# Expert layer: the gathered rows of every job but the first are turned by four transposing DMAs instead of by TensorE

## The chip, the cores and the metric

The kernel runs on one core of a Trainium2 chip. Time is the device time of one execution in microseconds (us). The engines are TensorE (PE, with its weight loads as PEld), VectorE (DVE), ScalarE (ACT), GpSimd (POOL) and SyncE (SP), which here only issues DMAs.

## The reference, cut to what matters

Two two-layer blocks work on a 256 x 1024 activation in float32: token mixers and dense feed-forward layers, and as the very last layer before the final norm a mixture of experts. Only that expert layer is touched:

```
logits = h @ router                      # 256 tokens, 8 experts
top_v, top_i = top_k(logits, 2); top_w = softmax(top_v)
for e in range(8):
    gate_e = sum(where(top_i == e, top_w, 0))
    out += gate_e * (silu(h @ w1[e]) * (h @ w3[e])) @ w2[e]   # 1024 -> 3584 -> 1024
```

## The kernel before, in words

**Arithmetic.** Every float32 product is made of three matmuls: an operand is rounded to a `hi` part, the rest is `lo`, and hi·hi, lo·hi and hi·lo are added in PSUM. ACT makes `w_hi` from `raw`, DVE makes `w_lo = raw - w_hi`; the same is done for activations (`xhi`/`xlo`, `ghi`/`glo`).

**The weights.** They come as one stream of 1 MB chunks, 128 x 2048 numbers each, in SP's queue (`fetch`), into a ring of `RAW` = 6 buffers, and `HI` = 3 buffers for `w_hi`. A chunk's fetch is issued when PE has used the chunk six before it; ACT converts a chunk (`conv`) when PE has used the one three before it.

**The expert layer.** Its work is a list of jobs, here eight, one expert each with at most 128 gathered tokens. A job has J = 14 blocks of 256 hidden columns and 42 chunks: per block two "up" chunks (`up`, k = 0 to 3 and 4 to 7, 12 matmuls each) and one "down" chunk (`down`, 12 matmuls), in the order that `job_walk` writes out for all engines: up of block j+1, transposes of block j's gated product (`turn`), up of block j+1, down of block j. The last down chunk of a job runs inside the next job, as its second chunk. In this document the chunks of a job are numbered 0 to 41, and those of the next job go on with 42: chunks 39 and 40 are the up halves of block 13, 41 is the down of block 12, 42 and 44 are the up halves of the next job's block 0, 43 is the down of block 13.

**The rows of the next job.** `fetch_rows(e + 1)` on POOL reads the job's list of tokens and gathers their 1024-wide rows into `xg` by an indirect DMA, early in job e. At the end of job e (the `late` place of `job_walk`, behind chunk 40) PE turns `xg` by eight 128 x 128 transposes into two PSUM banks (`next_rows`); ACT rounds these to `xhi` and DVE subtracts to `xlo` (`gathered`), one half of four column blocks at a time. Both engines do this in their instruction order ahead of the conversion of chunk 43. Chunk 42 needs the first half, chunk 44 the second.

**Transposing DMAs.** The feed-forward layers and mixers before the expert layer turn some of their tiles by DMA: POOL splits a float32 tile 128 x 256 into two planes of 16-bit halves (`split_halves`), SP's queue sends `dma_start_transpose`, POOL joins the planes (`join_halves`). In the expert layer there is none of it.

Of the kernel before, what the change touches and what calls it, by code (L numbers as in the profile page):

```python
# [7 lines left out]
F32 = mybir.dt.float32  # L8
# [3 lines left out]
U16 = mybir.dt.uint16  # L12
# [233 lines left out]
def program(nc, a, out, stop=99):  # L246

    ctx = ExitStack()
    with ctx:
# [177 lines left out]
        pulse = sb("pulse", [P, 2], at=u_at + 25568)  # L427
        zero_i = sb("zero_i", [P, JOBS * 16], I32, at=u_at + 25600)
        back = [sb("back0", [P, NT, D], at=g_at + 8192), sb("back1", [P, NT, D], at=g_at + 20480)]
        hnorm = sb("hnorm", [P, NT, D], at=g_at + 20480)  # L430
        jobs_f = sb("jobs_f", [P, 8], at=u_at + 16384)
        jobs_i = sb("jobs_i", [P, 8], I32, at=u_at + 16448)
        if top[0] > base + room:
# [34 lines left out]
        silu_done, ghi_done = sem("silu_done"), sem("gated_hi")  # L468
        planes_out, planes_in = sem("planes_out"), [sem(f"planes_in{t}") for t in range(NT)]
        gturn_ready, glo_done = sem("gated_turned"), sem("gated_lo")  # L470
        route_m, route_e = sem("route_max"), sem("route_exp")
        chosen_ready, routed = sem("chosen_ready"), sem("routed")
        router_rounded, router_split = sem("router_rounded"), sem("router_split")
# [82 lines left out]
        for k in phases:  # L556
# [42 lines left out]
            else:  # L599
                J = FFJ[k[0]]  # L600
                FFB[k] = ffb
                if k[0] == "moe":
                    claim((k, "logits"), X[0])
                    claim((k, "router"), X[0])
                    claim((k, "rank"), X[1])
                    claim((k, "gather"), 2, 3)
                    u0, f0 = list(uses), list(fulls)
                    for j in range(J):
                        claim((k, "U", j), j % 2, streamed=True)
                        if j == J - 1:  # L610
                            claim((k, "next"), 2, 3)
                        claim((k, "T", j), j % 2)
                    claim((k, "D"), X[0], X[1], streamed=True)

                    JU, JF = [m - n for m, n in zip(uses, u0)], [m - n for m, n in zip(fulls, f0)]
                    HALF[k, "last"] = len(HALF) + 1
                    claim((k, "turned"), X[2])
                    for b in (2, 3):
                        uses[b], fulls[b] = uses[b] - 1, fulls[b] - 1
# [163 lines left out]
        def _(sp):  # L783
# [32 lines left out]
            def job(e, expert, before):  # L816
                for o in range(per):
                    fetch(c0 - 1 + o, chunk(before, per - 1) if o == 1 else chunk(expert, max(o - 1, 0)), e, per)

            for n in range(per - 1):  # L820
                fetch(c0 + n, a["wexpert"][0, n])
# [24 lines left out]
        def _(pe):  # L846
# [572 lines left out]
                last.then_inc(w_used, 1)  # L1419

            def expert_job(k, J, e, first, last):
                c0, per = CH[k] - 1, 3 * J

                def up(j, it, c, half):
                    b = j % 2
                    if half == 0:
                        pe.wait_ge(free[b], use((k, "U", j), b) + 2 * it + JU[b] * e)
                    if j == 0:

                        pe.wait_ge(free[2 + half], ev((k, "gather"), 2 + half) + JU[2 + half] * e)  # L1430
                    s, h = (c0 + c) % RAW, (c0 + c) % HI
                    pe.wait_ge(lo_ready, c0 + c + 1 + 6 * it + per * e)
                    for m in range(4):
# [2 lines left out]
                        mm(bank[b][:, :], xlo[:, kt, 0:P], hi[:, h, w], start=False, stop=False)  # L1436
                        last = mm(bank[b][:, :], xhi[:, kt, 0:P], lo[:, s, w], start=False, stop=kt == KT - 1)  # L1437
                    last.then_inc(w_used, 1)

                def next_rows():  # L1440

                    pe.wait_ge(xg_in, 16 * e + 16)
                    for i in range(2):
                        b = 2 + i
                        pe.wait_ge(free[b], use((k, "next"), b) + JU[b] * e)
                        for m in range(4):
                            last = tr(bank[b][:, m * P:m * P + P], xg[:, (4 * i + m) * P:(4 * i + m + 1) * P])
# [15 lines left out]
                def down(j, it, c):  # L1463
                    if j == 0:
                        for b in (X[0], X[1]):
# [2 lines left out]
                              between=(lambda: turn_block(J - 1, 0)) if last and j == J - 2 else lambda: None)  # L1468

                job_walk(pe, J, first, last, lambda j, it, c: up(j, it, c, 0), turn, lambda j, it, c: up(j, it, c, 1), down,  # L1470
                         lambda: None, next_rows)

            pe.wait_ge(ident_loaded, 16)
            for k, ready in zip(phases, XREADY):
# [43 lines left out]
        def _(act):  # L1518
# [366 lines left out]
            def gathered(k, e):  # L1885

                for i in range(2):
                    b = 2 + i
                    act.wait_ge(full[b], fl((k, "gather"), b) + JF[b] * e)
# [14 lines left out]
            def expert_job(k, J, e, first, last):  # L1904
# [17 lines left out]
                    if j == 0 and not first:  # L1922
                        rows_done(k, J, 1, e, halves=(1,))

                job_walk(act, J, first, last, lambda j, it, c: conv(c0 + c + 2, it, e, per), turn, up_done, down, lambda: None, lambda: gathered(k, e + 1))

            def rotation():

# [62 lines left out]
        def _(dve):  # L1991
# [572 lines left out]
            def pick_last(k, e):  # L2564
# [47 lines left out]
            def expert_job(k, J, e, first, last):  # L2612
# [28 lines left out]
                def turn(j, it):  # L2641
# [2 lines left out]
                                    ghi[:, :, j % 2, :].bitcast(F32), ALU.subtract).then_inc(free[j % 2], 1)  # L2644

                job_walk(dve, J, first, last, lambda j, it, c: conv(c0 + c + 2, it, e, per), turn, up_done, down,
                         lambda: return_tables() if first else None, lambda: gathered(k, e + 1), after)

            def route(k):

# [180 lines left out]
        def _(pool):  # L2831
# [151 lines left out]
            def expert_jobs(k):  # L2983
# [19 lines left out]
                def job(e, first, last):  # L3003
# [7 lines left out]
                    if last:  # L3011
                        G.tensor_tensor(pulse[:, 1:2], pulse[:, 0:1], pulse[:, 0:1], ALU.add).then_inc(pulsed, 1)
                    else:
                        if not first:
                            for b in (2, 3):
# [98 lines left out]
```

## Time and profile before

| | us |
|---|---|
| median of 3 runs (lowest, highest) | 2463.35 (2463.17, 2463.86) |
| profiled execution | 2463.62 |
| its span, first to last instruction | 2462.0 |
| PE busy in the span | 2443.0 (99%) |
| DVE / ACT / POOL busy | 1825.6 / 1525.6 / 369.9 |

The profiled execution lies 0.3 us above the median, so that what is worked out from it holds for the median. The granted TensorE clock is 0.999 of 2.4 GHz over the span. The expert jobs follow each other about every 119 us between 1495 and 2450 us of the span. A line of the timeline is start, duration, engine, source line, operation, tiles and count, with the idle time before it and what ended that in brackets. Matmuls are pipelined: each is busy for about 0.39 us, while they start every 0.23 us.

### The profile page before, as it was taken

Reading aid. Unit: us, or ns where it says so; the run is one execution under the profiler, and the core shown is the slowest. Engines: PE = TensorE matmul, PEld = TensorE weight load, DVE = VectorE, ACT = ScalarE, POOL = GpSimd, SP = SyncE. Lnnn points to the kernel's source line nnn. Section 1 sums busy time; section 2 is a strip of 40 time slices with the busy share of each in tenths; the row PEclk is TensorE's granted clock in tenths of the full one; section 3 lists DMA queues with packets and bytes.
Section 4 is the critical chain, followed back from the end, with each engine's and each line's share of the span. In section 5 each row is a group of like instructions: output and inputs, shape, how many; then the busy total and the mean of one; then the engine's idle time right before and its main releaser. Section 6 shows DMA issues by size and latency. Waiting matters only on the chain.

```text
span 2462.0 us, 31798 instructions
## 1 busy us (share of the span) xinstructions
PE 2443.0 (99%) x11518; PEld 1998.5 (81%) x11518; DVE 1825.6 (74%) x1841; ACT 1525.6 (62%) x1587; POOL 369.9 (15%) x383
## 2 busy tenths in 40 slices
PE   8999999999999999999999999999999999999998
PEld 7888888888888887888888887888888888888887
DVE  6788655668765555665555768988889889988998
ACT  6665544656554455555445556777777777777776
POOL 0522111043022123112104113000000000000011
PEclk9999999999999999999999999999999999999999
DMA  6565566556556676556656557999999999999996
GB/s 259 182 187 172 185 216 205 173 172 191 172 177 215 210 216 197 184 172 208 216 188 203 180 183 303 375 378 378 387 373 386 375 386 373 385 370 391 366 401 270
DMA packets 158429, 650.02 MB, mean 264 GB/s; under 512 B 77950, under 2 KB 78326, under 8 KB 83585
## 3 DMA queue, kind: packets, MB, share of 16 engines
q1 hardware_dynamic: 153328, 632.90, 72.2%
q0 software_dynamic: 4720, 15.57, 1.7%
q8 instruction: 58, 0.95, 0.2%
q10 hardware_dynamic: 288, 0.33, 0.0%
q14 instruction: 35, 0.28, 0.0%
HBM read 625.00 MB, written 7.48 MB: 257 GB/s over the span
## 4 chain that ended last, share of the span: by engine, by line
PE 99%; DMA 0%; ACT 0%; issue 0%; DVE 0%; ACTq 0%; SPq 0%; DVEq 0%
PE bank L869 14%; PE bank L871 13%; PE bank L870 13%; PE bank L1437 8%; PE bank L1435 8%; PE bank L1436 8%; PE bank L1408 4%; PE bank L1410 4%; PE bank L1409 4%; PE bank L884 4%; PE bank L886 4%; PE bank L885 4%; PE bank L851 3%; PE bank L949 1%; PE bank L1251 1%; PE bank L1253 1%
## 5 line engine op out<-in xcount | busy, mean ns | idle before, releaser
L2006 DVE TENSOR_TENSOR w_lo<-raw,w_hi 128x2048 fp32r<-128x2048 f32 x583 | 1346.3, 2311 | 416.5 <-ACT w_hi L1528 402.6
L1528 ACT ACTIVATE w_hi<-raw 128x2048 fp32r<-128x2048 f32 (+1 forms) x588 | 1119.9, 1906 | 320.2 <-PE bank L886 117.3
L869 PE MATMUL bank<-w_hi,xhi 128*128 128x512 f32 x1456 | 576.8, 396 | 1.1 <-issue 0.4
L870 PE MATMUL bank<-w_hi,xlo 128*128 128x512 f32 x1456 | 567.6, 390 | 0.0
L871 PE MATMUL bank<-w_lo,xhi 128*128 128x512 f32 x1456 | 567.5, 390 | 0.0
L1435 PE MATMUL bank<-w_hi,xhi 128*128 128x512 f32 x896 | 358.5, 400 | 0.7 <-issue 0.7
L1437 PE MATMUL bank<-w_lo,xhi 128*128 128x512 f32 x896 | 350.0, 391 | 0.0
L1436 PE MATMUL bank<-w_hi,xlo 128*128 128x512 f32 x896 | 349.5, 390 | 0.0
L869 PEld LDWEIGHTS bank<-w_hi,xhi 128*128 128x128 f32 x1456 | 273.5, 188 | 66.9 <-issue 7.0
L871 PEld LDWEIGHTS bank<-w_lo,xhi 128*128 128x128 f32 x1456 | 273.5, 188 | 58.1
L870 PEld LDWEIGHTS bank<-w_hi,xlo 128*128 128x128 f32 x1456 | 273.8, 188 | 54.3
L1437 PEld LDWEIGHTS bank<-w_lo,xhi 128*128 128x128 f32 x896 | 168.2, 188 | 35.5
L1435 PEld LDWEIGHTS bank<-w_hi,xhi 128*128 128x128 f32 x896 | 168.3, 188 | 32.8 <-issue 1.1
L1436 PEld LDWEIGHTS bank<-w_hi,xlo 128*128 128x128 f32 x896 | 168.6, 188 | 31.5
L1408 PE MATMUL bank<-w_hi,ghi 128*128 128x512 f32 x448 | 175.2, 391 | 0.1
L1410 PE MATMUL bank<-w_lo,ghi 128*128 128x512 f32 x448 | 174.4, 389 | 0.0
L1409 PE MATMUL bank<-w_hi,glo 128*128 128x512 f32 x448 | 174.3, 389 | 0.0
L3008 POOL DMA_DIRECT2D expert_rows<-y x7 | 4.1, 584 | 742.9 <-ACT y L1528 742.9
L1528 ACT ACTIVATE ghi<-bank 128x256 fp32r<-128x256 f32 x118 | 45.0, 384 | 108.6 <-PE bank L851 108.6
L884 PE MATMUL bank<-w_hi,ghi 128*128 128x512 f32 x264 | 103.5, 392 | 0.0
L886 PE MATMUL bank<-w_lo,ghi 128*128 128x512 f32 x264 | 102.8, 389 | 0.0
L885 PE MATMUL bank<-w_hi,glo 128*128 128x512 f32 x264 | 102.7, 389 | 0.0
(398 smaller groups left out, 2550.5 us busy)
## 6 DMA issues: line engine op xcount, KB each, us to landing
raw<-in_wexpert SPq DMA_DIRECT2D x336, 1024.0 KB, 5.1
raw<-in_wdense SPq DMA_DIRECT2D x248, 1024.0 KB, 4.9
expert_rows<-y POOLq DMA_DIRECT2D x7, 512.0 KB, 4.7
planes_t<-planes SPq DMA_TRANSPOSE x124, 3.2
expert_rows<-back POOLq DMA_DIRECT2D x3, 512.0 KB, 4.2
x<-in_x SPq DMA_DIRECT2D x2, 512.0 KB, 5.0
raw<-in_wdense SPq DMA_DIRECT2D x4, 256.0 KB, 6.2
biasT<-bias_rows POOLq DMA_DIRECT2D x1, 1024.0 KB, 6.7
```

The lines of the kernel that those rows point to most:

```text
L869: mm(bank[banks[t]][:, :], xhi[:, k0 + k, tok], wh, start=start and k == 0, stop=False)
L870: mm(bank[banks[t]][:, :], xlo[:, k0 + k, tok], wh, start=False, stop=False)
L871: last = mm(bank[banks[t]][:, :], xhi[:, k0 + k, tok], wl, start=False, stop=stop and k == 3)
L884: mm(b, xh, hi[:, h, o:o + 512], start=first and k == 0, stop=False)
L1408: mm(dst, ghi[:, m, j % 2, :], hi[:, h, w], start=first, stop=False)
L1409: mm(dst, glo[:, m, j % 2, :], hi[:, h, w], start=False, stop=False)
L1410: return mm(dst, ghi[:, m, j % 2, :], lo[:, s, w], start=False, stop=final)
L1435: mm(bank[b][:, :], xhi[:, kt, 0:P], hi[:, h, w], start=kt == 0, stop=False)
L1436: mm(bank[b][:, :], xlo[:, kt, 0:P], hi[:, h, w], start=False, stop=False)
L1437: last = mm(bank[b][:, :], xhi[:, kt, 0:P], lo[:, s, w], start=False, stop=kt == KT - 1)
L1528: return nc.scalar.activation(dst, src, f, **kw)
L2006: V.tensor_tensor(lo[:, c % RAW, :], raw[:, c % RAW, :], hi[:, c % HI, :].bitcast(F32), ALU.subtract).then_inc(lo_ready, 1)
```

## The change

For every job but the first, PE's eight transposes go. Instead POOL, once `xg` has arrived, splits it into four pairs of planes (`row_planes`, four copies); SP's queue sends four transposing DMAs, two behind the fetch of the next job's first chunk (42) and two behind that of chunk 43; POOL waits for all four, then joins them with four copies into `xturned`; and ACT and DVE take `xhi` and `xlo` from `xturned` in SBUF, at the same places of their order as before (`next_rows`). PE waits for `rows_split` (DVE's `xlo`) where it waited for the banks, and at the first half of block 12 for `row_planes_out`, so that the planes are written before SP is let on to the transposing DMAs. The first job is as it was.

```diff
@@ block.sync, job(e, expert, before)
                 for o in range(per):
                     fetch(c0 - 1 + o, chunk(before, per - 1) if o == 1 else chunk(expert, max(o - 1, 0)), e, per)
+                    if o < 2:
+                        for i in (2 * o, 2 * o + 1):
+                            sp.dma_start_transpose(row_planes_t[:, i], row_planes[:, i, :]).then_inc(row_planes_in[i], 16)
@@ block.tensor, expert_job
+                    if j == J - 2 and half == 0 and not final:
+                        pe.wait_ge(row_planes_out, 4 * e + 8)
                     if j == 0:
-                        pe.wait_ge(free[2 + half], ev((k, "gather"), 2 + half) + JU[2 + half] * e)
+                        if first:
+                            pe.wait_ge(free[2 + half], ev((k, "gather"), 2 + half))
+                        else:
+                            pe.wait_ge(rows_split, 2 * e + half + 1)
...
-                def next_rows():
-                    pe.wait_ge(xg_in, 16 * e + 16)
-                    for i in range(2):
-                        b = 2 + i
-                        pe.wait_ge(free[b], use((k, "next"), b) + JU[b] * e)
-                        for m in range(4):
-                            last = tr(bank[b][:, m * P:m * P + P], xg[:, (4 * i + m) * P:(4 * i + m + 1) * P])
-                        last.then_inc(full[b], 1)
@@ block.scalar
+            def next_rows(e):
+                for i in range(2):
+                    act.wait_ge(rows_turned, 4 * e + 2 * i + 2)
+                    go(xhi[:, 4 * i:4 * i + 4, 0:P], xturned[:, 4 * i:4 * i + 4, :], ACT.Copy).then_inc(gather_hi, 1)
@@ block.vector
+            def next_rows(e, first):
+                for i in range(2):
+                    rows = slice(4 * i, 4 * i + 4)
+                    dve.wait_ge(gather_hi, 2 * e + i + 3)
+                    V.tensor_tensor(xlo[:, rows, 0:P], xturned[:, rows, :], xhi[:, rows, 0:P].bitcast(F32), ALU.subtract).then_inc(rows_split, 3 if first and i == 0 else 1)
@@ block.gpsimd, job(e, first, last), not last
-                        if not first:
-                            for b in (2, 3):
-                                pool.wait_ge(full[b], fl((k, "next"), b) + JF[b] * (e - 1))
-                        fetch_rows(e + 1)
+                        ...
+                        fetch_rows(e + 1)
+                        pool.wait_ge(xg_in, 16 * e + 16)
+                        G.tensor_tensor(pulse[:, 2:3], pulse[:, 0:1], pulse[:, 0:1], ALU.add)
+                        for i in range(4):
+                            G.tensor_copy(row_planes[:, i, :].rearrange("p (h n) -> p h n", h=2),
+                                          xg[:, i * FB:i * FB + FB].bitcast(U16).rearrange("p (n h) -> p h n", h=2)).then_inc(row_planes_out, 5 if first and i == 0 else 1)
+                        if not first:
+                            pool.wait_ge(rows_split, 2 * e + 2)
+                            G.tensor_tensor(pulse[:, 3:4], pulse[:, 0:1], pulse[:, 0:1], ALU.add)
+                        for i in range(4):
+                            pool.wait_ge(row_planes_in[i], 16 * e + 16)
+                            G.tensor_tensor(pulse[:, 4 + i:5 + i], pulse[:, 0:1], pulse[:, 0:1], ALU.add)
+                        for i in range(4):
+                            G.tensor_copy(xturned[:, 2 * i:2 * i + 2, :].rearrange("p m n -> p (m n)").bitcast(U16).rearrange("p (m n h) -> p m n h", m=2, h=2),
+                                          row_planes_t[:, i].rearrange("p (h m) n -> p m n h", h=2)).then_inc(rows_turned, 1)
```

SP's queue at the head of its loop over jobs, before: two fetches (of chunks 42 and 43), with the register work for the wait between them.

```order
L824 ISA
L796 ISA
L796 DMA raw<-in_wexpert 128x2048
L795 REGISTER_ALU
L796 ISA
L796 DMA raw<-in_wexpert 128x2048
```

The same place now:

```order
L828 ISA
L797 ISA
L797 DMA raw<-in_wexpert 128x2048
L822 DMA_TRANSPOSE row_planes_t<-row_planes 128x4x128 x2
L796 REGISTER_ALU
L797 ISA
L797 DMA raw<-in_wexpert 128x2048
L822 DMA_TRANSPOSE row_planes_t<-row_planes 128x4x128 x2
```

Two transposing DMAs stand behind each of the two fetches, ahead of the fetch of the chunk that follows.

PE at the end of a job in its loop, before: the last matmuls of chunk 40, the transposes of the rows, the first matmul of chunk 41.

```order
L1436 MATMUL bank<-w_hi,xlo 128x512
L1437 MATMUL bank<-w_lo,xhi 128x512
L1442 ISA
L851 MATMUL bank<-ident_t,xg 128x128 x8
L1401 REGISTER_ALU
L1404 REGISTER_ALU
L1408 MATMUL bank<-w_hi,ghi 128x512
```

The same place now:

```order
L1445 MATMUL bank<-w_hi,xlo 128x512
L1446 MATMUL bank<-w_lo,xhi 128x512
L1405 REGISTER_ALU
L1408 REGISTER_ALU
L1412 MATMUL bank<-w_hi,ghi 128x512
```

The eight transposes and the wait ahead of them are gone; nothing else moved on PE there.

POOL's loop over jobs, before: the finished rows `y` go out, the list of the next job comes in, the rows are gathered.

```order
L3008 DMA expert_rows<-y 128x1024
L3009 REGISTER_ALU
L3016 REGISTER_ALU
L2998 ISA
L2998 DMA slot_i<-slot_rows 128x1
L3000 TENSOR_TENSOR pulse<-pulse 128x1
L3001 DMA xg<-normal_rows,slot_i 128x1024
```

The end of the loop now, from the gather on:

```order
L3013 DMA xg<-normal_rows,slot_i 128x1024
L3031 REGISTER_ALU
L3032 TENSOR_TENSOR pulse<-pulse 128x1
L3034 COPY row_planes<-xg 128x512 x4
L3037 ISA
L3038 TENSOR_TENSOR pulse<-pulse 128x1
L3041 TENSOR_TENSOR pulse<-pulse 128x1 x4
L3043 COPY xturned<-row_planes_t 128x512 x4
```

Four copies into planes, a `pulse` (an addition of one column) behind each wait, and only behind the fourth of these the four copies that join; POOL's loop ends with them, where it ended with the gather.

## Rows read from the trace of the kernel before

**Rows 1.** Busy time by stretch, one expert job. Busy (count), granted clock, DMA share, GB/s.

```profile
1853.00:1972.00 119.00, 119.00 (x546) 98.22 (x545) 106.98 (x73) 90.74 (x76) 2.60 (x4) 1.00 0.97 380
```

**Rows 2.** Groups by line and form, the expert layer: busy us, mean ns, idle.

```profile
L851 PE MATMUL bank<-ident_t,xg 128*128 128x128 f32 x56 | 7.2, 272 | 0.0
```

**Rows 3.** Timeline of PE at the end of the second job.

```profile
1733.63 0.39 PE L1437 MATMUL bank<-w_lo,xhi 128*128 128x512 f32 x1
...
1733.86 1.03 PE L851 MATMUL bank<-ident_t,xg 128*128 128x128 f32 x8
...
1735.20 0.39 PE L1410 MATMUL bank<-w_lo,ghi 128*128 128x512 f32 x1
...
1735.43 0.39 PE L1408 MATMUL bank<-w_hi,ghi 128*128 128x512 f32 x1
...
1737.61 0.48 PE L1435 MATMUL bank<-w_hi,xhi 128*128 128x512 f32 x1
...
1740.43 0.39 PE L1408 MATMUL bank<-w_hi,ghi 128*128 128x512 f32 x1
```

**Rows 4.** Timeline of ACT at the same place.

```profile
1734.06 0.38 ACT L1528 ACTIVATE silu<-bank 128x256 f32<-128x256 f32 x1 [0.55 <-PE bank L1437]
...
1734.50 1.09 ACT L1528 ACTIVATE xhi<-bank 128x512 fp32r<-128x512 f32 x2
...
1735.47 1.92 ACT L1528 ACTIVATE w_hi<-raw 128x2048 fp32r<-128x2048 f32 x1
```

**Rows 5.** Timeline of DVE at the same place.

```profile
1730.33 2.29 DVE L2006 TENSOR_TENSOR w_lo<-raw,w_hi 128x2048 fp32r<-128x2048 f32 x1 [0.16 <-ACT w_hi L1528]
...
1733.54 2.29 DVE L2006 TENSOR_TENSOR w_lo<-raw,w_hi 128x2048 fp32r<-128x2048 f32 x1 [0.59 <-ACT w_hi L1528]
...
1736.08 1.28 DVE L2579 TENSOR_TENSOR xlo<-bank,xhi 128x512 fp32r<-128x512 f32 x2
...
1737.42 2.29 DVE L2006 TENSOR_TENSOR w_lo<-raw,w_hi 128x2048 fp32r<-128x2048 f32 x1
...
1739.62 0.42 DVE L2643 TENSOR_TENSOR glo<-bank,ghi 128x256 fp32r<-128x256 f32 x1
```

**Rows 6.** Fetch of chunk 43 there: timeline of SP, and its line's time to landing.

```profile
1725.81 0.33 SPq L796 DMA_DIRECT2D raw<-in_wexpert  x1
...
DMA to landing us min/median/max: 4.8/4.8/4.8
```

**Rows 7.** A mixer's fetch and the two transposing DMAs behind it, each line's own view.

```profile
L796 SPq DMA_DIRECT2D raw<-in_wdense x1: 327/327/327, 1349.5 to 1349.5; - x1
...
DMA to landing us min/median/max: 5.4/5.4/5.4
...
L810 SPq DMA_TRANSPOSE planes_t<-planes x2: 1194/1229/1264, 1350.1 to 1351.3; - x2
...
DMA to landing us min/median/max: 4.8/5.1/5.4
```

**Rows 8.** The joining copies' line, and one beside DVE: timelines of POOL and DVE.

```profile
L2858 POOL COPY gturn<-planes_t x60: 664/672/1981, 289.8 to 1260.8; 128x512 uint16<-128x512 uint16 x60
...
1346.85 2.63 POOL L2858 COPY P2m<-planes_t 128x512 uint16<-128x512 uint16 x1 [0.71 <-DMA planes_t<-planes]
...
1346.65 2.29 DVE L2006 TENSOR_TENSOR w_lo<-raw,w_hi 128x2048 fp32r<-128x2048 f32 x1 [0.93 <-ACT w_hi L1528]
```

**Rows 9.** Two copies of POOL with a DVE operation that comes between: both timelines.

```profile
1126.50 3.23 POOL L2851 COPY planes<-gprod 128x512 uint16<-128x512 uint16 x2 [5.04 <-DVE gprod L2542]
...
1126.75 2.51 DVE L2006 TENSOR_TENSOR w_lo<-raw,w_hi 128x2048 fp32r<-128x2048 f32 x1
```

**Rows 10.** DMA: a feed-forward stretch, the transposing DMAs in it, ACT's wait in the jobs.

```profile
287.00:470.00 183.00, 182.81 (x827) 150.43 (x825) 99.03 (x89) 86.20 (x96) 29.13 (x42) 1.00 0.63 200
...
L810 SPq DMA_TRANSPOSE planes_t<-planes x20: 1191/1202/1343, 287.3 to 428.1; - x20
...
ACT w_hi L1528 <- DMA raw<-in_wexpert: 0.8, 1, 0.8
```

More of the change, by code:

```diff
@@ L426, in program @@
         slot_i = sb("slot_i", [P, 1], I32, at=u_at + 25568 - 32)
-        pulse = sb("pulse", [P, 2], at=u_at + 25568)
+        pulse = sb("pulse", [P, 8], at=u_at + 25568)
         zero_i = sb("zero_i", [P, JOBS * 16], I32, at=u_at + 25600)
@@ L430, in program @@
         hnorm = sb("hnorm", [P, NT, D], at=g_at + 20480)
+        row_planes = sb("row_planes", [P, 4, 2 * FB], U16, at=g_at)
+        row_planes_t = sb("row_planes_t", [P, 4, 4, P], U16, at=g_at + 4096)
+        xturned = sb("xturned", [P, KT, P], at=g_at + 28672)
         jobs_f = sb("jobs_f", [P, 8], at=u_at + 16384)
@@ L470, in program @@
         gturn_ready, glo_done = sem("gated_turned"), sem("gated_lo")
+        row_planes_out, row_planes_in = sem("row_planes_out"), [sem(f"row_planes_in{i}") for i in range(4)]
+        rows_turned, rows_split = sem("rows_turned"), sem("rows_split")
         route_m, route_e = sem("route_max"), sem("route_exp")
@@ L609, in program @@
                         claim((k, "U", j), j % 2, streamed=True)
-                        if j == J - 1:
-                            claim((k, "next"), 2, 3)
                         claim((k, "T", j), j % 2)
@@ L617, in program @@
                     claim((k, "turned"), X[2])
-                    for b in (2, 3):
-                        uses[b], fulls[b] = uses[b] - 1, fulls[b] - 1
                     claim((k, "scatter"), X[3], 2, 3, X[2])
@@ L1421, in expert_job @@
             def expert_job(k, J, e, first, last):
-                c0, per = CH[k] - 1, 3 * J
+                c0, per, final = CH[k] - 1, 3 * J, last
                 def up(j, it, c, half):
@@ L1470, in expert_job @@
                 job_walk(pe, J, first, last, lambda j, it, c: up(j, it, c, 0), turn, lambda j, it, c: up(j, it, c, 1), down,
-                         lambda: None, next_rows)
+                         lambda: None, lambda: None)
             pe.wait_ge(ident_loaded, 16)
@@ L1888, in gathered @@
                     b = 2 + i
-                    act.wait_ge(full[b], fl((k, "gather"), b) + JF[b] * e)
+                    act.wait_ge(full[b], fl((k, "gather"), b))
                     go(xhi[:, 4 * i:4 * i + 4, 0:P], bank[b][:, :].rearrange("p (m n) -> p m n", m=4), ACT.Copy).then_inc(gather_hi, 1)
+            def next_rows(e):
+                for i in range(2):
+                    act.wait_ge(rows_turned, 4 * e + 2 * i + 2)
+                    go(xhi[:, 4 * i:4 * i + 4, 0:P], xturned[:, 4 * i:4 * i + 4, :], ACT.Copy).then_inc(gather_hi, 1)
             def rows_done(k, J, o, e, by_half=False, halves=(0, 1)):
@@ L1923, in turn @@
                         rows_done(k, J, 1, e, halves=(1,))
-                job_walk(act, J, first, last, lambda j, it, c: conv(c0 + c + 2, it, e, per), turn, up_done, down, lambda: None, lambda: gathered(k, e + 1))
+                job_walk(act, J, first, last, lambda j, it, c: conv(c0 + c + 2, it, e, per), turn, up_done, down, lambda: None, lambda: next_rows(e))
             def rotation():
@@ L2646, in expert_job @@
                 job_walk(dve, J, first, last, lambda j, it, c: conv(c0 + c + 2, it, e, per), turn, up_done, down,
-                         lambda: return_tables() if first else None, lambda: gathered(k, e + 1), after)
+                         lambda: return_tables() if first else None, lambda: next_rows(e, first), after)
             def route(k):
@@ L3013, in job @@
                     else:
-                        if not first:
-                            for b in (2, 3):
-                                pool.wait_ge(full[b], fl((k, "next"), b) + JF[b] * (e - 1))
-                        fetch_rows(e + 1)
+                        if first:
+                            pool.wait_ge(full[3], fl((k, "gather"), 3))
+                        else:
+                            pool.wait_ge(row_planes_out, 4 * e + 4)
+                        fetch_rows(e + 1)
[4 more added lines that the diff above has]
+                                          xg[:, i * FB:i * FB + FB].bitcast(U16).rearrange("p (n h) -> p h n", h=2)).then_inc(row_planes_out, 5 if first and i == 0 else 1)
+                        if not first:
+                            pool.wait_ge(rows_split, 2 * e + 2)
[6 more added lines that the diff above has]
+                                          row_planes_t[:, i].rearrange("p (h m) n -> p m n h", h=2)).then_inc(rows_turned, 1)
                 nj = each_job(pool, job)
```

## The prediction

> **What bounds the kernel now.** I read the busy time by stretch first. In an expert job PE is busy for 119.00 of 119.00 us, at a granted clock of 1.00 (the 2.4 GHz level), DVE for 106.98, ACT for 90.74 and POOL for 2.60 [rows 1]. So PE bounds the layer; a change pays only by what it takes off PE, as long as nothing else comes late, and DVE with 12 us free per job is the next engine. Then I read the groups by line: the transposes of the gathered rows are 56, eight at each of seven job ends [rows 2]. Then the timelines of PE, ACT and DVE at one such end, from chunk 40 to chunk 43; the other ends look the same, about 119 us apart. There the reader is to see that two engines are nearly tight at once. DVE runs from 1733.54 to 1740.04 with hardly a gap: `w_lo` of chunk 42, the gated product, the two `xlo`, `w_lo` of chunk 43, `glo` of block 13 [rows 5]. PE starts chunk 43, which needs that `glo`, at 1740.43 [rows 3], 0.39 us later.
>
> **What is removed.** The last matmul of chunk 40 starts at 1733.63, the fourth of chunk 41 at 1735.43; matmuls start every 0.23 us (1735.20 to 1735.43), so without the transposes the fourth would start at 1733.63 + 4 x 0.23 = 1734.55 [rows 3]. They cost 0.88 us of PE at each end, 6.2 us for seven. But ACT began `xhi` at 1734.50, right behind the silu that ended at 1734.44 [rows 4]: the transposes held up neither ACT nor DVE, and without them `glo` is ready at 1740.04 as before. PE would come to chunk 43 at 1740.43 - 0.88 = 1739.55 and wait until about 1740.1. So the removal is worth some 0.35 us per end, 2.4 us in all, even if the new path is in time.
>
> **What is added, off the path.** The four splitting copies stand early in a job, right behind the gather. One takes 0.67 us by the joining copies' line [rows 8]; DVE's 12 us free per job [rows 1] cover what four of them can hold it up, 2.7 us. Without that cover it would be 2.7 us per job. PE's new wait for `row_planes_out` stands at chunk 36 of 42, long after these copies: nothing. On SP two transposing DMAs take 1.19 to 1.26 us each to issue [rows 7], 2.5 us, and fit between two fetches that follow PE's chunks (119 / 42 = 2.8 us).
>
> **What is added, on the path.** The joined rows must be there when ACT wants them, at 1734.45 and, for the second half, 1735.05.
>
> *Landing.* Chunk 43's fetch is issued at 1725.81 and lands 4.8 us later, at 1730.6 [rows 6]. A mixer's fetch, issued at 1349.5, landed at 1354.9; the two transposing DMAs behind it, issued at 1350.1 and 1351.3, landed 5.4 and 4.8 us after their issue, at about 1355.5 and 1356.1 [rows 7]. So each lands 0.6 us after what is ahead of it in the queue. Two of them ahead of chunk 43 push it to 1731.8, and two behind it land at 1732.4 and 1733.0. Bounds: the last is issued at 1725.81 + 0.33 + 1.2 = 1727.4 and lands after 4.8 us at best, 1732.2 (no push); with 5.4 us and the push of 1.2 us it is 1734.0. No row shows a transposing DMA in a queue as full as this one; I take 1733.0.
>
> *Joining beside DVE.* A POOL copy that began 0.2 us into a `w_lo` operation took 2.63 us in place of 0.67: it ended at 1349.48, 0.54 us after that operation's end at 1348.94 [rows 8]. So a copy makes no headway while DVE subtracts two SBUF tiles. Of two copies started at 1126.50 with a `w_lo` wanting to run from 1126.75, the pair took 3.23 us, and the DVE operation 2.51 in place of 2.29 [rows 9]: it waited out the first copy and then went ahead of the second. The Trainium skill says the same in "SBUF — State Buffer", section "SBUF: two separate sides": VectorE with two SBUF inputs and a GpSimd instruction that reads SBUF take one port pair in turn, whole instructions long. By it the new `xlo`, whose two inputs both lie in SBUF, is locked out as well; no row shows that case, and the sum doesn't use it.
>
> *The sum at one end.* DVE is free of such an operation from 1730.33 + 2.29 = 1732.62 to 1733.54 [rows 5]. All four waits precede the first copy, so this begins at 1733.1 (0.1 for the `pulse`, which no row shows alone) and ends at 1733.8; `w_lo` of chunk 42 waits for it and runs to 1736.1; the second copy ends 0.54 later, 1736.6, the third and fourth at 1737.3 and 1738.0. ACT's `xhi` of the second half (1.09 / 2 = 0.55, I take 0.6) ends at 1738.6, its conversion of chunk 43 (1.92) [rows 4] at 1740.5, DVE's `w_lo` of it (2.29) at 1742.8, `glo` 0.33 after that (1739.71 to 1740.04) [rows 5] at 1743.1; PE starts chunk 43 at 1743.2 in place of 1740.43. That is 2.8 us later per end, with the removed transposes already in it. PE shows it as two gaps, since chunk 42 needs the first half of `xlo` as well. Behind chunk 43 the order is as before and PE binds again, so nothing is won back. Seven ends: 19.4 us. 2463.6 + 19.4 = **2483 us**, 0.8% slower; the median of the runs is 0.3 us lower than the profiled execution and gives the same. By the bounds of the landing: at 1732.2 the first copy still is the only one ahead of chunk 42's `w_lo`, which it then doesn't delay, +2.5 us per end (2481); from 1733.5 on, all four copies come behind it (1735.83), the last at 1738.6, +3.4 (2487). With what the copies' and `xhi`'s times can add, this case spans 2478 to 2490.
>
> **Rivals.**
> - *The new path is in time or nearly so: no change.* For: POOL has 116 of 119 us free. Against: rows 8. It takes copies that are not held up by DVE and a last landing by 1732.3: four copies (2.7 us) then end at 1735.05, and the 0.35 us per end is gained, 2463.6 - 2.4 = 2461. With the landing at 1733.0 and copies that DVE doesn't hold up the last ends at 1735.8, 0.75 us behind ACT's 1735.05; 0.75 - 0.35 = +0.4 per end, 2466. If DVE also ran ahead more than rows 5 show, PE's whole 6.2 us: 2457.
> - *POOL keeps the pair through its four copies.* Then they end at 1735.8, `w_lo` of chunk 42 at 1738.1, the gated product and both `xlo` 1.6 us later (1735.83 to 1737.36 in rows 5 takes 1.5) at 1739.7, `w_lo` of chunk 43 at 1742.0, PE's chunk 43 at 1742.4: +2.0 per end, 2478. Against: rows 9, where DVE came between.
> - *The transposing DMAs land late, in a queue that is nearly full.* From a landing at L after 1735.8 the end costs L + 0.1 + 2.7 + 0.6 + 1.92 + 2.29 + 0.33 + 0.15 - 1740.43, so +5.6 at L = 1738 and 2503 in all. For: the DMA share is 0.97 at 380 GB/s [rows 1]. The feed-forward stretch has 0.63 at 200 GB/s [rows 10]; at rows 1's ratio 200 GB/s would be 0.51, and 0.12 x 183 us over 20 transposing DMAs is 1.1 us of all DMA engines each, 4.4 us per job against 0.03 x 119 = 3.6 spare. Against: ACT waited for weights once, 0.8 us, in all the jobs [rows 10], and a PE gap of 2.7 us at each end gives the queue more than the 0.8 that it lacks. The Trainium skill ("DMA: Bandwidth & Descriptors", section "Bandwidth") puts HBM's limit per core at about 358 GB/s; the 380 of this trace is above it, so here I go by the trace. By that limit the queue would have no room at all and the job grow by the 4.4 us, an estimate from that page's figure.
>
> **How the numbers follow.** The forecast has 0.62; POOL keeping the pair, or another sum between 2468 and 2478, 0.15; late landing, 2490 to 2510, 0.12; in time, 0.08, and with PE's whole gain 0.03. A measurement of this kernel tells 0.2%, 4.9 us, from no change. Faster by more than that (below 2458.4) is the last case alone, 0.03; within it 0.08; slower 0.89. The range leaves out the cases without a stall and the far end of the late landing: 2469 to 2497; the forecast's own is 2478 to 2490.
>
> **What would show it.** Right: no `ident_t,xg` transposes; at each of seven job ends two PE gaps of together 3 to 4 us, ahead of chunks 42 and 43, released by DVE's `xlo` and `glo`; ACT idle for 2 to 3.5 us ahead of its two `xhi`, waiting for POOL; the joining copies broken up around chunk 42's `w_lo`, the one behind it showing over 2 us; the last transposing DMA landing near 1733.0 on the scale above. Wrong: ACT finding `xturned` ready; PE gaps in mid-job or waits of ACT for `raw`, which would put the loss into the weights' queue; a granted clock below 1.00 in the jobs.

## The result and the profile after

| | before | after |
|---|---|---|
| median of 4 runs (lowest, highest), us | 2463.32 (2463.17, 2463.86) | 2484.39 (2483.24, 2484.69) |
| span of the profiled execution, us | 2462.0 | 2482.9 |
| granted TensorE clock over the span | 0.999 | 0.998 |

The changed kernel takes 1.0084 times as long, 95% interval 1.0072 to 1.0096: 21 us more. The forecast was 2483 us with a range of 2469 to 2497.

The busy time by stretch, after: from the second job end to the third; the end of the fourth job, in which PE waits; two stretches of 3.4 us behind it. Columns as in [rows 1].

```profile
1739.00:1860.40 121.40, 118.40 (x534) 96.98 (x533) 107.36 (x72) 90.27 (x74) 20.19 (x19) 1.00 0.98 376
1985.60:1988.60 3.00, 0.45 (x2) 0.02 (x1) 2.75 (x3) 3.00 (x4) 0.00 (x0) 1.00 0.95 352
1989.70:1993.10 3.40, 3.40 (x10) 2.62 (x9) 3.17 (x2) 0.00 (x0) 0.00 (x0) 0.50 0.19 80
1993.20:1996.60 3.40, 3.40 (x16) 2.81 (x16) 1.44 (x1) 3.02 (x4) 0.00 (x0) 1.00 0.60 202
```

A job now takes 121.4 us in place of about 119 [rows 1], and 3.0 us of it PE is not busy. The third row shows something that the forecast has no term for: the granted clock at 0.50 (1.2 GHz), with 10 matmuls in 3.40 us where the next stretch has 16.

The timelines at the second job end, the place of [rows 3 to 5]. Everything here lies 2.57 us later than before, since the first end has already cost that: the silu of 1734.06 [rows 4] stands at 1736.63. PE first (matmuls of the same chunk left out):

```profile
1739.15 0.38 PE L855 MATMUL bank<-ident_t,gprod 128*128 128x128 f32 x2
1740.97 0.49 PE L1444 MATMUL bank<-w_hi,xhi 128*128 128x512 f32 x1 [1.43 <-DVE xlo L2584]
...
1745.56 0.49 PE L1412 MATMUL bank<-w_hi,ghi 128*128 128x512 f32 x1 [1.56 <-DVE glo L2655]
```

Two gaps that were not there: 1.43 us ahead of chunk 42, for `xlo`, and 1.56 us ahead of chunk 43, for `glo`. Then POOL, and the joining copies' line in that stretch (least, median, longest in ns):

```profile
1735.12 0.20 POOL L3041 TENSOR_TENSOR pulse<-pulse 128x1 f32<-128x1 f32 x1 [2.18 <-DMA row_planes_t<-row_planes]
1735.60 0.20 POOL L3041 TENSOR_TENSOR pulse<-pulse 128x1 f32<-128x1 f32 x1 [0.28 <-DMA row_planes_t<-row_planes]
1735.72 4.57 POOL L3043 COPY xturned<-row_planes_t 128x512 uint16<-128x512 uint16 x4
...
L3043 POOL COPY xturned<-row_planes_t x4: 662/666/2743, 1735.7 to 1739.6; 128x512 uint16<-128x512 uint16 x4
```

DVE and ACT:

```profile
1736.11 2.44 DVE L2011 TENSOR_TENSOR w_lo<-raw,w_hi 128x2048 fp32r<-128x2048 f32 x1 [0.59 <-ACT w_hi L1527]
1738.46 0.41 DVE L2649 TENSOR_TENSOR gprod<-bank,silu 128x256 f32<-128x256 f32 x1
1739.77 1.07 DVE L2584 TENSOR_TENSOR xlo<-xturned,xhi 128x512 fp32r<-128x512 f32 x1 [0.89 <-ACT xhi L1527]
1740.99 0.69 DVE L2584 TENSOR_TENSOR xlo<-xturned,xhi 128x512 fp32r<-128x512 f32 x1 [0.15 <-ACT xhi L1527]
1742.79 2.29 DVE L2011 TENSOR_TENSOR w_lo<-raw,w_hi 128x2048 fp32r<-128x2048 f32 x1 [1.12 <-ACT w_hi L1527]
1745.00 0.42 DVE L2655 TENSOR_TENSOR glo<-bank,ghi 128x256 fp32r<-128x256 f32 x1
```

```profile
1736.63 0.39 ACT L1527 ACTIVATE silu<-bank 128x256 f32<-128x256 f32 x1 [0.56 <-PE bank L1446]
1739.11 0.63 ACT L1527 ACTIVATE xhi<-xturned 128x512 fp32r<-128x512 f32 x1 [2.09 <-POOL xturned L3043]
1740.32 0.63 ACT L1527 ACTIVATE xhi<-xturned 128x512 fp32r<-128x512 f32 x1 [0.59 <-POOL xturned L3043]
1740.86 1.90 ACT L1527 ACTIVATE w_hi<-raw 128x2048 fp32r<-128x2048 f32 x1
```

Read together: the last transposing DMA has landed when the fourth pulse starts (1735.60); the first copy runs from 1735.72; `w_lo` of chunk 42 comes 0.39 us into it and goes next; the second copy takes 2.74 us, until 0.5 after the end of that `w_lo`; two more follow at 0.66. Only then ACT makes its second `xhi`, and the conversion of chunk 43, `w_lo` and `glo` stand in a row behind it.

The waits from 1600 to 2470 us, all seven job ends among them, by engine and line (us in total, times, longest):

```profile
ACT xhi L1527 <- POOL xturned L3043: 19.2, 13, 2.8
PEld bank L1412 <- DVE w_lo L2011: 14.8, 7, 3.0
PE bank L1412 <- DVE glo L2655: 11.9, 7, 2.6
...
PE bank L1444 <- DVE xlo L2584: 9.9, 7, 1.7
...
ACT w_hi L1527 <- DMA raw<-in_wexpert: 1.8, 2, 1.2
```

PE's two gaps are there seven times each, 11.9 and 9.9 us. ACT's waits for weights came to 1.8 us in all (0.8 before, [rows 10]), so the weights' queue is not where most of the time went.

**The sum.** The period is the time from the start of one job's chunk 43 to the start of the next one's. It was 118.64 us before. Four of the six periods are now 121.3 to 121.4 us, so an end costs 2.7 us. The third is 121.65, since the blocks of that job take 8.44 us in place of 8.41 (more on this at e5). The fourth, 123.05, holds the slow clock, some 1.45 us, and two blocks that are 0.25 us longer together, where the longer of ACT's two waits for weights (1.16 us) falls in with POOL's splitting copies. On the spans, the first end is reached 2.5 us later, the six periods add 10.9 + 3.0 + 4.4 us, and the rest behind the last end 0.15: 20.9 us, the whole difference between them.

### The profile page after: what moved, and what is told of

It reads as the page before. It is cut to its first block, busy times and chain, and to the rows that moved or that the text cites. A ratio compares the mean times of both kernels' runs of the same rounds, so it can differ in the third digit from the quotient of the medians.

```text
span 2482.9 us, 31820 instructions
## 1 busy us (share of the span) xinstructions
PE 2442.1 (98%) x11462; PEld 1992.5 (80%) x11462; DVE 1831.6 (74%) x1841; ACT 1524.2 (61%) x1587; POOL 481.6 (19%) x480
## 4 chain that ended last, share of the span: by engine, by line
PE 90%; DMA 3%; POOL 2%; issue 1%; SPq 1%; ACT 1%; DVE 1%; ACTq 0%; DVEq 0%; POOLq 0%
PE bank L873 13%; PE bank L874 13%; PE bank L875 13%; PE bank L1446 7%; PE bank L1444 7%; PE bank L1445 7%; PE bank L1412 4%; PE bank L888 4%; PE bank L890 4%; PE bank L889 4%; PE bank L1414 4%; PE bank L1413 4%; PE bank L855 2%; DMA row_planes_t<-row_planes 2%; POOL xturned L3043 1%
## 5 line engine op out<-in xcount | busy, mean ns | idle before, releaser
L1412 PE MATMUL bank<-w_hi,ghi 128*128 128x512 f32 x448 | 176.0, 393 | 12.1 <-DVE glo L2655 12.1
L1414 PE MATMUL bank<-w_lo,ghi 128*128 128x512 f32 x448 | 175.2, 391 | 0.0
L1413 PE MATMUL bank<-w_hi,glo 128*128 128x512 f32 x448 | 175.0, 391 | 0.0
L2863 POOL COPY planes<-gprod 128x512 uint16<-128x512 uint16 x60 | 41.4, 720 | 386.5 <-DVE gprod L2547 386.5
L2981 POOL TENSOR_TENSOR u<-u,gates 128x512 f32<-128x512 f32 x32 | 61.1, 1941 | 261.7 <-DVE gates L2459 261.7
L1412 PEld LDWEIGHTS bank<-w_hi,ghi 128*128 128x128 f32 x448 | 84.4, 188 | 33.5 <-DVE w_lo L2011 14.8
L3041 POOL TENSOR_TENSOR pulse<-pulse 128x1 f32<-128x1 f32 x28 | 13.8, 505 | 496.8 <-DMA row_planes_t<-row_planes 496.8
```

Source lines behind the costliest of these rows:

```text
L1412: mm(dst, ghi[:, m, j % 2, :], hi[:, h, w], start=first, stop=False)
L1413: mm(dst, glo[:, m, j % 2, :], hi[:, h, w], start=False, stop=False)
L1414: return mm(dst, ghi[:, m, j % 2, :], lo[:, s, w], start=False, stop=final)
```

## The experiments

The theory: joining copies of POOL and `w_lo` of DVE take turns at SBUF, whole instructions long, and as all four copies start only behind the last landing, one full `w_lo` comes between them. Rivals: the landing itself is late; the weights' queue suffers from the transposing DMAs; the removal of PE's work is worth something else than thought. Kernel before in these runs: 2463.63 us, in the last three 2463.66.

**e1: the removal alone.** No turning of the rows at all: `xhi` and `xlo` come from a constant tile, the gathered rows aren't used.

```diff
-                        for i in (2 * o, 2 * o + 1):
-                            sp.dma_start_transpose(row_planes_t[:, i], row_planes[:, i, :]).then_inc(row_planes_in[i], 16)
...
+                            G.memset(xturned[:, :, :], 0.5).then_inc(rows_turned, 64)
...
-                            G.tensor_copy(row_planes[:, i, :].rearrange("p (h n) -> p h n", h=2),
...
-                            G.tensor_copy(xturned[:, 2 * i:2 * i + 2, :].rearrange("p m n -> p (m n)").bitcast(U16).rearrange("p (m n h) -> p m n h", m=2, h=2),
```

> The removal alone: PE's eight transposes per job end are gone, and nothing is put in their place (no planes, no transposing DMAs, no joining; xhi and xlo of every job but the first come from a constant tile, so the turned rows are left out of the result). PE keeps a wait for the gather in its place at chunk 36. My theory: DVE's chain (w_lo of chunk 42, two xlo, w_lo of chunk 43, glo of block 13) binds at once, so only 0.35 us per end is gained, 2463.3 - 2.4 = 2461 us (2460 to 2462.5). Rival, PE alone binds there: all of 0.88 us per end, 2457 us.

Measured 2462.48 us (2461.74 to 2465.16), ratio 0.9999 [0.9990, 1.0008]; the period is 118.41, 0.23 less than before. Waits of PE at the ends:

```profile
PEld bank L1409 <- DVE w_lo L2008: 3.1, 6, 0.6
...
PE bank L1441 <- DVE xlo L2581: 1.2, 1, 1.2
```

The 1.2 us stand at the first end; at each of the others PE waits some 0.2 us. Taking 0.88 us of PE away per end buys 0.23; most of the rest turns into a wait for DVE. Even a turning that cost nothing could not have made this kernel measurably faster at this place.

**e2: without the joining copies.** The splitting copies, the transposing DMAs and their waits stay; the fourth pulse stands for the copies, and `xturned` is a constant tile.

```diff
+                            last_pulse = G.tensor_tensor(pulse[:, 4 + i:5 + i], pulse[:, 0:1], pulse[:, 0:1], ALU.add)
+                        last_pulse.then_inc(rows_turned, 4)
-                            G.tensor_copy(xturned[:, 2 * i:2 * i + 2, :].rearrange("p m n -> p (m n)").bitcast(U16).rearrange("p (m n h) -> p m n h", m=2, h=2),
-                                          row_planes_t[:, i].rearrange("p (h m) n -> p m n h", h=2)).then_inc(rows_turned, 1)
```

> The changed kernel without the four joining copies: POOL still splits the rows, SP still sends the four transposing DMAs, POOL still waits for all four; the last pulse releases ACT, and xturned is a constant tile (the joining is left out of the result). My theory, the loss is in joining beside DVE: the last landing is just in time for ACT, so 2461 to 2464 us. Rival, the transposing DMAs themselves (late landing, SP's issue, weights pushed back): most of the loss stays, 2475 us or more. Rival, the splitting copies in mid-job hold DVE up: 2465 to 2470 us.

Measured 2465.12 us (2462.34 to 2468.53), ratio 1.0008 [0.9999, 1.0017], period 118.75: a little above what was expected, and 19 us below the changed kernel. The joining copies are the loss. What is left, 1.5 us against before, is not clear of noise, and it touches the range of the rival that has the splitting copies hold DVE up. But the profile puts it elsewhere: PE's waits at the ends are as short as in e1 (0.2 us each behind the first), and the 0.34 us that the period is longer are in mid-job, where every block takes 8.44 us in place of 8.41. The changed kernel has the same splitting copies and, in most jobs, 8.41 (see e5).

**e3: memsets in their place.** POOL writes the same four quarters and reads nothing; `xturned` is constant.

```diff
-                            G.tensor_copy(xturned[:, 2 * i:2 * i + 2, :].rearrange("p m n -> p (m n)").bitcast(U16).rearrange("p (m n h) -> p m n h", m=2, h=2),
-                                          row_planes_t[:, i].rearrange("p (h m) n -> p m n h", h=2)).then_inc(rows_turned, 1)
+                            G.memset(xturned[:, 2 * i:2 * i + 2, :].rearrange("p m n -> p (m n)").bitcast(U16), 16128).then_inc(rows_turned, 1)
```

> The changed kernel with each of the four joining copies replaced by a memset of the same piece of xturned, so that POOL does four operations at that place which write but read no SBUF (the joining is left out of the result). My theory, a POOL operation that reads SBUF is kept out while DVE subtracts two SBUF tiles: memsets of some 0.3 to 0.6 us are not, PE comes 0 to 0.5 us per end later than without any, 2462 to 2466 us, and none of them shows over 1 us. Rival, any POOL operation is kept out: 2480 us or more, with one memset at each end over 2 us. Rival, it is one more step in a row that costs, whatever it is: about 2475 us.

Measured 2467.12 us (2464.35 to 2469.29), ratio 1.0013 [1.0004, 1.0022]. Line view of the memsets; POOL and DVE at the second end:

```profile
L3043 POOL MEMSET xturned<- x28: 517/521/527, 1615.1 to 2328.7; 128x512 uint16 x28
...
1733.60 1.92 POOL L3043 MEMSET xturned<- 128x512 uint16 x4
...
1734.40 2.29 DVE L2011 TENSOR_TENSOR w_lo<-raw,w_hi 128x2048 fp32r<-128x2048 f32 x1 [0.59 <-ACT w_hi L1527]
```

Same place, same number of instructions, same bytes written; four take 1.92 us with a `w_lo` running beside the last two of them, and neither side is held up. At the third end all four (1852.72 to 1854.64) lie inside a `w_lo` (1852.79 to 1855.08) and take the same 1.92 us. It is the reading that takes turns. The executions of this kernel lie between 2464 and 2469 us and the profiled one (2464.65) is among the lowest; the trace doesn't show what the others add.

**e4: the whole change, earlier.** The computation is complete. The transposing DMAs go behind the fetches of chunks 30 to 33, one each, and the joining copies follow in mid-job; PE waits for the planes at block 8.

```diff
+            SENT = (30, 31, 32, 33)
...
+                    if o in SENT and send:
+                        send_rows(e, o)
...
-                    if j == J - 2 and half == 0 and not final:
+                    if j == 8 and half == 0 and not final:
                         pe.wait_ge(row_planes_out, 4 * e + 8)
```

> The whole change, but the four transposing DMAs go behind the fetches of chunks 30, 31, 32 and 33 of the job before, one each, and POOL joins in mid-job (PE waits for the planes at chunk 24 in place of 36, with its loop over blocks run out into straight code from there on so that it can). My theory: the rows are in xturned about ten chunks before ACT wants them, the broken-up copies lie in DVE's free time, and what is left is the removal's gain: 2461 to 2464 us. Rival, four more DMAs in a queue that is nearly full cost their time wherever they stand: 2468 us or more, with ACT waiting for raw. Rival, POOL's copies cost DVE, and so PE, as much in mid-job: 2480 us.

Measured 2463.23 us (2462.54 to 2466.58), ratio 1.0000 [0.9991, 1.0009], period 118.41. The joining copies at one end, and their line over all:

```profile
1708.10 4.57 POOL L3059 COPY xturned<-row_planes_t 128x512 uint16<-128x512 uint16 x4
...
L3059 POOL COPY xturned<-row_planes_t x28: 657/676/2746, 1586.5 to 2302.3; 128x512 uint16<-128x512 uint16 x28
```

The copies are held up just as long as in the changed kernel (4.57 us for four), and PE loses nothing by it, because nobody waits for them there. The loss is one of place. At one of the places ACT did wait for weights (1.09, 0.69 and 0.30 us), and that period is 118.98; the other five are 118.4. The time is that of before within the noise, as e1 says it must be.

**e5: earlier, and one half of the rows later on DVE.** e4, and besides the second half of `xhi` and `xlo` comes behind `glo` of block 13 instead of ahead of chunk 43's conversion.

```diff
-                job_walk(act, J, first, last, lambda j, it, c: conv(c0 + c + 2, it, e, per), turn, up_done, down, lambda: None, lambda: next_rows(e))
+                job_walk(act, J, first, last, lambda j, it, c: conv(c0 + c + 2, it, e, per), turn, up_done, down, lambda: None, lambda: next_rows(e, (0,)), later=lambda: next_rows(e, (1,)))
```

> The whole change with the transposing DMAs sent ten chunks earlier (as in the run before it), and besides ACT and DVE take the second half of xhi and xlo behind glo of block 13 instead of ahead of chunk 43's conversion. The computation is complete. Theory (with the joining copies out of the way, only the chain lo42, gated product, xlo, lo43, glo of DVE keeps PE from winning the 0.88 us per end that its eight transposes took): 0.6 us less per end than with the early sending alone, period of a job 117.8 us, 2458 to 2460. Rival (the half moved is only late in the next place: it stands ahead of chunk 44's w_lo, which PE needs 2.8 us after chunk 43): the gap moves from chunk 43 to chunk 44, period still 118.3 to 118.5, 2462 to 2464.

Measured 2462.94 us (2460.71 to 2463.64), ratio 0.9996 [0.9987, 1.0005], period 118.3. The time is the rival's, but not by its mechanism: behind the first end, where PE waits 1.18 us ahead of chunk 42, no gap of PE at an end is longer than 0.13 us, ahead of chunk 44 neither. What the ends gave is gone in mid-job, where a block takes 8.44 us (a down chunk begins at 2234.09, the next at 2242.53) in place of 8.41 (2242.93 to 2251.34 before), at a granted clock of 1.00. PE, DVE and ACT show no wait that accounts for it, and the DMA share doesn't either: it is 1.00 to 1.02 there, but 1.00 in e3 too, whose blocks take 8.41.

These longer blocks don't come from this edit. A job has them from end to end or not at all, bar a few blocks: all jobs in the profiles of e2 and e5, the first and the fourth in the changed kernel (in the fourth down chunks begin at 1911.95, 1920.39 and 1928.82), the first three in e7, none in the kernel before, e1, e3, e4 and e6. Thirteen blocks of 0.03 us in seven jobs would be 2.7 us, an estimate; that is about the step between executions of one kernel here (e1: 2461.7 to 2462.5 and 2464.3 to 2465.2), and one execution of e5 took 2460.71. So the ends did give part of what the theory says, some 0.4 us each over e4 (118.41 less 118.33, and 0.32 of longer blocks put back), and whether that reaches the time is not settled. The cause of the longer blocks stays open.

**e6: each joining copy behind its own landing.** The changed kernel with one line less.

```diff
                         for i in range(4):
                             pool.wait_ge(row_planes_in[i], 16 * e + 16)
                             G.tensor_tensor(pulse[:, 4 + i:5 + i], pulse[:, 0:1], pulse[:, 0:1], ALU.add)
-                        for i in range(4):
                             G.tensor_copy(xturned[:, 2 * i:2 * i + 2, :].rearrange("p m n -> p (m n)").bitcast(U16).rearrange("p (m n h) -> p m n h", m=2, h=2),
```

> The changed kernel with one edit: each joining copy stands right behind the wait for its own transposing DMA, instead of all four behind the fourth wait. The computation is complete. Theory (an end is late because four copies that take turns with DVE begin only when the last DMA has landed): the first two DMAs land some 4 us before the last, so two copies are done by then; the third and the fourth remain, of which one or both come behind chunk 42's w_lo. The last copy ends 1.6 to 3.5 us sooner, the end loses 0 to 1.3 us in place of 2.75, 2463 to 2472. Rival (the last landing itself, or the queue of the weights, sets the end): no copy's place matters, 2480 to 2485.

Measured 2491.96 us (2490.77 to 2492.80), ratio 1.0116 [1.0100, 1.0131]: slower than the changed kernel, above both expectations. POOL and DVE at the second end:

```profile
1731.01 1.48 POOL L3041 TENSOR_TENSOR pulse<-pulse 128x1 f32<-128x1 f32 x1 [67.95 <-DMA row_planes_t<-row_planes]
1732.42 0.66 POOL L3042 COPY xturned<-row_planes_t 128x512 uint16<-128x512 uint16 x1
1733.04 2.25 POOL L3041 TENSOR_TENSOR pulse<-pulse 128x1 f32<-128x1 f32 x1
1735.23 0.66 POOL L3042 COPY xturned<-row_planes_t 128x512 uint16<-128x512 uint16 x1
1735.86 2.29 POOL L3041 TENSOR_TENSOR pulse<-pulse 128x1 f32<-128x1 f32 x1
1738.08 0.66 POOL L3042 COPY xturned<-row_planes_t 128x512 uint16<-128x512 uint16 x1
1738.71 0.64 POOL L3041 TENSOR_TENSOR pulse<-pulse 128x1 f32<-128x1 f32 x1
1739.29 0.66 POOL L3042 COPY xturned<-row_planes_t 128x512 uint16<-128x512 uint16 x1
```

```profile
1730.14 2.29 DVE L2011 TENSOR_TENSOR w_lo<-raw,w_hi 128x2048 fp32r<-128x2048 f32 x1
1732.58 2.65 DVE L2011 TENSOR_TENSOR w_lo<-raw,w_hi 128x2048 fp32r<-128x2048 f32 x1
...
1735.80 2.29 DVE L2011 TENSOR_TENSOR w_lo<-raw,w_hi 128x2048 fp32r<-128x2048 f32 x1 [0.23 <-ACT w_hi L1527]
...
1738.34 0.96 DVE L2584 TENSOR_TENSOR xlo<-xturned,xhi 128x512 fp32r<-128x512 f32 x1
```

The copies did begin 3.3 us sooner (1732.42 against 1735.72), and yet the last ends at 1739.95 against 1740.29, with this end itself 0.3 us earlier (PE's last matmul of chunk 40 starts at 1735.90 against 1736.20). Each pulse behind the first, one column wide, waits like a copy: 2.25 us until one `w_lo` has ended, 2.29 until the next has, 0.64 behind `xlo`. And each copy between finds DVE's next operation waiting at its end. So here POOL gets one pulse and one copy for each DVE operation, whenever it begins. My expectation counted the copies and forgot that a pulse also reads SBUF. The rival that the last landing sets the end falls here too: the fourth pulse starts at 1738.71 without a wait for a DMA ahead of it.

That makes the end equally late, not 7.6 us worse over the kernel. The rest is the clock: six of the seven ends have nearly their whole wait in one gap (PE's 2.80 us ahead of chunk 43 below), and behind each of the six the granted clock is at 0.50 for 3.4 us. PE's line, and the stretches of the gap and behind it:

```profile
1745.21 0.79 PE L1412 MATMUL bank<-w_hi,ghi 128*128 128x512 f32 x1 [2.80 <-DVE glo L2655]
...
1742.20:1745.20 3.00, 0.21 (x1) 0.00 (x0) 2.75 (x3) 3.00 (x4) 0.00 (x0) 1.00 0.96 391
1745.20:1748.60 3.40, 3.39 (x8) 2.73 (x9) 3.40 (x2) 1.08 (x1) 0.00 (x0) 0.50 0.57 234
```

The periods with a fall in them are 122.8 to 123.1, some 1.45 above the 121.35 of the changed kernel without one, and behind the last end, the sixth with a fall, the rest of the layer takes 119.9 us in place of 118.3. Six falls in place of one, at 1.4 to 1.6 us each, are some 7 us; the two profiled spans differ by 6.8.

**e7: the changed kernel a second time,** for the clock; no edit.

> The changed kernel once more, for a second profile. If the fall of the granted clock to 0.5 behind the fourth job end belongs to the PE gap of 2.73 us that stood there (two joining copies ahead of chunk 42's w_lo, so that the whole wait falls ahead of chunk 43), it comes back only at an end with such a single long gap, and costs 1.5 to 2 us there; an end whose wait is split 1.6 and 1.7 shows 1.00 throughout. If it is an accident of the execution, it is elsewhere or absent though such a gap is there.

One execution, 2485.66 us, span 2484.0. Two falls of the clock, behind gaps of PE of 2.49 us (ahead of chunk 43) and 2.18 us (ahead of chunk 42); a third such gap, 2.67 us at the last end, has none. The gap and the stretch behind it, of the first, and of the one without:

```profile
1864.80:1867.50 2.70, 0.21 (x2) 0.03 (x1) 2.70 (x3) 2.70 (x3) 0.00 (x0) 1.00 0.93 340
1868.90:1872.30 3.40, 3.40 (x9) 2.68 (x9) 2.85 (x2) 0.53 (x1) 0.00 (x0) 0.51 0.10 41
...
2352.60:2355.50 2.90, 0.23 (x2) 0.09 (x1) 2.85 (x3) 2.90 (x4) 0.00 (x0) 1.00 0.89 350
2355.50:2361.00 5.50, 5.50 (x25) 4.53 (x25) 4.75 (x3) 3.39 (x3) 0.00 (x0) 1.00 0.52 180
```

So it comes back with the undivided gap, though not with every one; at no end whose wait was split in two (gaps up to 1.80 us in the three profiles) was it seen. The first fall makes its period 122.80 us, 1.45 above 121.35, a little under the 1.5 to 2 expected. The second stands in chunk 42 and takes the place of the wait ahead of chunk 43, so that its period is 122.03, only 0.7 more. A single execution can't tell why the last gap went without one; that stays open.

## Why the prediction was right, step by step

The sum stands on the end at 1733 us. On that scale (2.57 us taken off) its terms came out so:

| | predicted | measured |
|---|---|---|
| chunk 43's fetch landed | 1731.8 | 1731.9 |
| last transposing DMA landed | 1733.0 | 1733.0 |
| first joining copy starts | 1733.1 | 1733.15 |
| `w_lo` of chunk 42 ends | 1736.1 | 1736.0 |
| last joining copy ends | 1738.0 | 1737.7 |
| second `xhi` ends | 1738.6 | 1738.4 |
| `w_lo` of chunk 43 ends | 1742.8 | 1742.5 |
| PE starts chunk 43 | 1743.2 | 1743.0 |
| per end, by the period | +2.8 | +2.7 |

- *The steps* came out within 0.3 us each. On the scale PE starts chunk 43 2.6 us later than before, not 2.8; but chunk 43 itself takes 2.86 us (1745.56 to 1748.42) in place of 2.72 (1740.43 to 1743.15), for which the forecast had no term. The two errors nearly cancel, and that part of the close agreement is luck.
- *The lock and its order* were read rightly from two places of the trace before [rows 8, 9]: the copy behind `w_lo` took 2.74 us, and DVE came between, so that "POOL keeps the pair" was out at this end. At the fourth end (PE's single gap) the first copy began 0.8 us ahead of chunk 42's `w_lo`, in place of 0.2 to 0.5, and two copies came ahead of it; PE's gaps were then 0.55 + 2.56 in place of 1.4 to 1.7 + 1.5 to 1.6, the same in sum. e2, e3 and e4 take the copy away, its reading, and its place, and each gives nearly all of the loss back.
- *The new `xlo`* is locked out as well: 1.07 us for the first half, behind a copy, against 0.69 for the second. The prediction named it from the Trainium skill ("SBUF — State Buffer", section "SBUF: two separate sides") without using it; it costs little, since ACT's second `xhi` comes later still.
- *The removal* was put at 0.35 us per end; alone it gives 0.23 (e1). The sum of the end doesn't use it, since PE waits there anyway, so the error did no harm.
- *The splitting copies* were priced at 2.7 us of POOL per job. They take 8.5, three of four held up by a `w_lo`, as the line below shows; DVE's operations beside them lengthen by a tenth or less (2.29 to 2.42), and PE has no gap there. The cover held in all but two jobs: in the first, two blocks beside the copies take 8.8 and 8.6 us, 0.5 us more (8.4 each in e1, which has no such copies), and behind the fourth end they cost the 0.25 us of the sum above. The price was three times too low, by the very lock that the next step used.

```profile
L3034 POOL COPY row_planes<-xg x28: 601/2668/2693, 1529.4 to 2268.8; 128x512 uint16<-128x512 uint16 x28
...
1776.17 8.49 POOL L3034 COPY row_planes<-xg 128x512 uint16<-128x512 uint16 x4
```

- *SP's issue* was called free. It is nearly: the fetch of chunk 43 is issued at 1728.64, 0.26 us late on the scale, since two transposing DMAs (1.22 to 1.33 us each) stand ahead of it. The landing came out as summed all the same.
- *Late landing* is out: ACT's waits for weights rose by 1 us in all, and 376 GB/s were moved in a job that is 2% longer. The 358 GB/s of the Trainium skill that was weighed there ("DMA: Bandwidth & Descriptors", section "Bandwidth") is, by the same section, about what each of two cores gets when both stream from one HBM domain; for a core whose neighbour is idle it lists up to 425. This kernel runs on one core, and its 376 to 380 lie between the two; the prediction weighed the figure without that condition.
- *What was missed* is the clock: "a granted clock below 1.00 in the jobs" stood among the signs that the prediction is wrong. It appeared once, some 1.45 us, right behind the single long gap, so it goes with the forecast's own cause and is not another one. The forecast is 1.4 us below the result: the clock, the longer blocks of one job (0.3) and the late weights (0.25) on one side, ends that cost a little less than summed on the other.

## What to carry to other kernels

Work taken off the busiest engine pays only as far as the next chain has slack: measure that first, by leaving the work out (here 0.23 of 0.88 us per end, before any price of the new path). In these traces a copy on GpSimd beside a VectorE that subtracts SBUF tiles almost without pause gets its turn once per VectorE instruction, so its price is the number of turns more than its length (beside a `w_lo` of 2.29 us up to 2.29 for one column and 2.7 for a copy of 512), and small helper operations that read SBUF count as turns. Give such a path slack by starting it long before it is needed, as e4 does, rather than by letting its pieces begin one by one, each behind a helper of its own, as e6 did.

## What the runs showed of the hardware that was not expected

- In the three profiles of e6 and of the changed kernel, ten PE gaps of 2.2 to 2.8 us stand in the expert layer; behind nine of them the granted clock is at 0.5 (1.2 GHz) for 3.4 us, behind one not. Eight of the falls cost 1.4 to 1.6 us, one 0.7. No gap of 1.80 us or less has one. Two short waits were cheaper than one long of the same sum (periods of 121.35 and 122.8 us, with gaps of 3.0 and 3.1 us).
- A POOL memset (0.52 us) beside DVE's `w_lo` is not held up; a one-column addition is, up to 2.29 us.
- Four copies on POOL during `w_lo` operations took 8.5 us in place of the 2.7 of four undisturbed ones, and DVE's operations were about 0.2 us longer over the same stretch: there POOL paid nearly all.
- The same twelve-matmul chunks of a job run in blocks of 8.41 us or of 8.44, nearly always from the job's start to its end, in one program and at one granted clock (1.00); no row shows why.
